# HGRN's recurrence with a tile of 128 tokens as one chunk

### Which function is being tuned?

```python
hq = silu(hq) * HG_DK ** -0.5
f = lb_h + (1.0 - lb_h) * sigmoid(hf)
log_f, k_in = log(f), 1.0 - f
# chunkwise, for each chunk of C tokens (any C gives the same o and S):
b = cumsum(log_f, axis=time)
A = einsum('td,sd,tsd->ts', q, k_in, exp(b_t - b_s) where s <= t)
o = A @ v + (q * exp(b)) @ S
S = S * exp(b_last)[:, None] + (k_in * exp(b_last - b)).T @ v
o = head_rmsnorm(o) * silu(gate)
```

### What does the change do?

A tile of 128 tokens is one chunk for the HGRN heads. The scan still restarts at token 64. A copy then takes the sums at tokens 63 and 127, and a subtraction takes the sum at token 63 off the first 64 tokens, so that all decays of a tile count from its middle. The mask is the whole causal triangle. The state is kept as it stands at the middle of the coming tile: its one decay per tile is the product of the tile's second half and the next tile's first half, which GpSimd multiplies into `stepS`. One update, decay and cast per tile are left; the cast alternates between two buffers. ScalarE's exponentials wait for the subtraction rather than the scan.

```diff
         lastP = [A(f"lastP{k}", [4, 2, 2], F32) for k in range(2)]
+        lastB = [A(f"lastB{k}", [2, 2, 2], F32) for k in range(2)]
+        stepS = A("stepS", [4], F32)
...
-            def decayed_hg(j, c):
-                g.wait_ge(v_Sh, 2 * j + c + 1)
-                last = lastP[j // 2 % 2][:, :, j % 2, c:c + 1]
-                g.tensor_tensor(out=Sh, in0=Sh, in1=last.broadcast_to([128, 4, 128]), op=ALU.mult).then_inc(g_Sh, 1)
+            def decayed_hg(j):
+                if j < 15:
+                    g.wait_ge(a_e1, (j + 1) // 2 * 2 + 2)
+                    if j >= 1:
+                        g.wait_ge(g_Sh, j)
+                    g.tensor_tensor(out=stepS, in0=lastP[j // 2 % 2][:, :, j % 2, 1],
+                                    in1=lastP[(j + 1) // 2 % 2][:, :, (j + 1) % 2, 0], op=ALU.mult).then_inc(g_step, 1)
+                    g.wait_ge(g_step, j + 1)
+                g.wait_ge(v_Sh, j + 1)
+                step = stepS if j < 15 else lastP[1][:, :, 1, 1]
+                g.tensor_tensor(out=Sh, in0=Sh, in1=bc_last(step, 128), op=ALU.mult).then_inc(g_Sh, 1)
...
-            def update_hg(j, c):
-                if c == 0:
-                    pe.wait_ge(v_ktmh, j + 1)
-                    pe.wait_ge(a_vph, j + 1)
-                    pe.wait_ge(v_Sr, j + 1)
-                else:
-                    pe.wait_ge(v_Sh, 2 * j + 1)
-                r = slice(64 * c, 64 * c + 64)
+            def update_hg(j):
+                pe.wait_ge(v_ktmh, j + 1)
+                pe.wait_ge(a_vph, j + 1)
+                pe.wait_ge(v_Sr, j + 1)
                 for h in range(4):
-                    mm = pe.matmul(PS4(RU)[:, h, :], lhsT=ktmh[r, h, :], rhs=vph[j % 2][r, h, :], start=True, stop=True)
-                mm.then_inc((p_u1, p_u2)[c], 1)
+                    mm = pe.matmul(PS4(RU)[:, h, :], lhsT=ktmh[:, h, :], rhs=vph[j % 2][:, h, :], start=True, stop=True)
+                mm.then_inc(p_u, 1)
 
             def out_hg(j):
                 pe.wait_ge(v_ATh, j + 1)
                 pe.wait_ge(v_t1r, j + 1)
-                pe.wait_ge(a_Sbh, 2 * j + 1)
+                if j >= 1:
+                    pe.wait_ge(a_Sbh, j)
                 for h in range(4):
                     pe.matmul(PS4(RO)[:, h, :], lhsT=vph[j % 2][:, h, :], rhs=ATh[:, h, :], start=True, stop=False)
-                    pe.matmul(PS4(RO)[:, h, 0:64], lhsT=Sbh[1][:, h, :], rhs=q_of(j, h)[:, 0:64], start=False, stop=False)
-                    mm = pe.matmul(PS4(RO)[:, h, 64:128], lhsT=Sbh[0][:, h, :], rhs=q_of(j, h)[:, 64:128], start=False, stop=True)
+                    mm = pe.matmul(PS4(RO)[:, h, :], lhsT=Sbh[j % 2][:, h, :], rhs=q_of(j, h), start=False, stop=True)
                 mm.then_inc(p_oh, 1)
...
                 out_ret(j)
-                update_hg(j, 0)
+                update_hg(j)
                 proj(*units[4])
...
                 out_hg(j)
-                update_hg(j, 1)
                 proj(*units[6])
...
-            def state_hg(j, c):
-                n = 2 * j + c
-                v.wait_ge((p_u1, p_u2)[c], j + 1)
-                if n >= 1:
-                    v.wait_ge(g_Sh, n)
-                    v.wait_ge(a_Sbh, n)
+            def state_hg(j):
+                v.wait_ge(p_u, j + 1)
+                if j >= 1:
+                    v.wait_ge(g_Sh, j)
+                    v.wait_ge(a_Sbh, j)
                 v.tensor_tensor(out=Sh, in0=Sh, in1=PS4(RU), op=ALU.subtract).then_inc(v_Sh, 1)
...
                 v.tensor_tensor_scan(out=B3[i % 2], data0=scanm[:, 0 if i < 16 else 1, :], data1=B2[i % 2], initial=0.0,
                                      op0=ALU.mult, op1=ALU.add).then_inc(v_scan, 1)
+                if i < 16:
+                    v.wait_ge(v_scan, i + 1)
+                    b3 = B3[i % 2].rearrange("p (h i c t) -> p h i c t", h=2, i=2, c=2)
+                    v.tensor_copy(out=lastB[i % 2], in_=b3[:, :, :, :, 63]).then_inc(v_ends, 1)
+                    v.wait_ge(v_ends, i + 1)
+                    b3 = B3[i % 2].rearrange("p (n c t) -> p n c t", n=4, c=2)[:, :, 0, :]
+                    mid = lastB[i % 2].rearrange("p h i c -> p (h i) c")[:, :, 0]
+                    v.tensor_tensor(out=b3, in0=b3, in1=bc_last(mid, 64), op=ALU.subtract).then_inc(v_mid, 1)
...
                 state_ret(j)
-                state_hg(j, 0)
+                state_hg(j)
                 gated_ret(j)
...
                     rotary(s, 1)
-                state_hg(j, 1)
                 gated_hg(j)
                 values_ret(s)
...
             def exp_f(i):
-                a.wait_ge(v_scan, i + 1)
+                a.wait_ge(v_mid if i < 16 else v_scan, i + 1)
                 if i < 16:
 
                     if i >= 4:
-                        a.wait_ge(g_Sh, 4 * (i // 2) - 4)
-                    ends = B3[i % 2].rearrange("p (h i c t) -> p h i c t", h=2, i=2, c=2)[:, :, :, :, 63]
-                    a.activation(out=lastP[i // 2 % 2][:, 2 * (i % 2):2 * (i % 2) + 2, :, :], in_=ends, func=AF.Exp)
+                        a.wait_ge(g_Sh, i // 2 * 2 - 2)
+                    a.activation(out=lastP[i // 2 % 2][:, 2 * (i % 2):2 * (i % 2) + 2, :, :], in_=lastB[i % 2], func=AF.Exp)
                 a.activation(out=B2[i % 2], in_=B3[i % 2], func=AF.Exp).then_inc(a_e1, 1)
...
-            def cast_hg(j, c):
-                a.wait_ge(g_Sh, 2 * j + c + 1)
-
-                if c == 1:
-                    a.wait_ge(p_oh, j + 1)
-                elif j >= 1:
+            def cast_hg(j):
+                a.wait_ge(g_Sh, j + 1)
+                if j >= 1:
                     a.wait_ge(p_oh, j)
-                a.activation(out=Sbh[c], in_=Sh, func=AF.Copy).then_inc(a_Sbh, 1)
+                a.activation(out=Sbh[(j + 1) % 2], in_=Sh, func=AF.Copy).then_inc(a_Sbh, 1)
...
                 if s % 2 == 0:
                     log_f(s)
-                cast_hg(j, 0)
                 if s % 2 == 0 and s < 16:
                     log_f(s + 1)
...
             def norm2(b, l):
                 t = first[b] + l
                 a.wait_ge(v_x1, t + 1)
+                if t == 0:
+                    a.wait_ge(g_ktm, NT)
...
-    masks[:, 1, :] = -1.0 * ((s <= t) & (s // 64 == t // 64))
+    masks[:, 1, :] = -1.0 * (s <= t)
```

More of the change, by code:

```diff
@@ L297, in build_nc @@
         a_Sbr = sem("a_Sbr")
-        p_u1 = sem("p_u1")
-        p_u2 = sem("p_u2")
+        p_u = sem("p_u")
+        v_ends = sem("v_ends")
+        v_mid = sem("v_mid")
+        g_step = sem("g_step")
         v_Sh = sem("v_Sh")
@@ L534, in _ @@
                     sp.dma_start(out=srp.rearrange("h p v -> p h v"), in_=Sr).then_inc(d_st, 16)
-                    sp.wait_ge(g_Sh, 32)
+                    sp.wait_ge(g_Sh, 16)
                     sp.dma_start(out=shp.rearrange("h p v -> p h v"), in_=Sh).then_inc(d_st, 16)
@@ L572, in _ @@
             g.memset(ones, 1.0).then_inc(g_init, 1)
-            g.memset(Sbh[1], 0.0).then_inc(g_init, 1)
+            g.memset(Sbh[0], 0.0).then_inc(g_init, 1)
             def stage(n):
@@ L633, in _ @@
                 decayed_ret(j)
-                decayed_hg(j, 0)
+                decayed_hg(j)
                 if s < NT:
@@ L639, in _ @@
                     rotated_k(s)
-                decayed_hg(j, 1)
                 normed_hg(j)
@@ L773, in update_ret @@
                 if j >= 1:
-                    pe.wait_ge(v_Sh, 2 * j)
+                    pe.wait_ge(v_Sh, j)
                 for h in range(4):
@@ L1054, in _ @@
             out_ret(15)
-            update_hg(15, 0)
+            update_hg(15)
             first_out_proj(2, 0)
@@ L1060, in _ @@
             out_hg(15)
-            update_hg(15, 1)
             h2_transposes(0, 1)
@@ L1076, in _ @@
             up_begin(5, 0, 256)
-            pe.wait_ge(v_Sh, 32)
+            pe.wait_ge(v_Sh, 16)
             for f in range(EARLY):
@@ L1119, in copy_ktmh @@
                 if j >= 1:
-                    v.wait_ge(p_u2, j)
+                    v.wait_ge(p_u, j)
                 v.tensor_copy(out=ktmh, in_=PST(T1)[:, 0:4, :]).then_inc(v_ktmh, 1)
@@ L1376, in _ @@
             residual(0, 1)
-            state_hg(15, 0)
+            state_hg(15)
             gated_ret(15)
             normed_residual(0, 1)
-            state_hg(15, 1)
             residual(0, 2)
@@ L1502, in copy_vph @@
                     a.wait_ge(p_oh, i - 1)
-                    a.wait_ge(p_u2, i - 1)
+                    a.wait_ge(p_u, i - 1)
                 a.activation(out=vph[i % 2], in_=PS4(bank_of[i, 6]), func=AF.Copy).then_inc(a_vph, 1)
@@ L1593, in _ @@
                     tanh_f(16)
-                    cast_hg(j - 1, 1)
+                    cast_hg(j - 1)
                     silu_q(16)
@@ L1626, in _ @@
             copy_vph(16)
-            cast_hg(14, 1)
+            cast_hg(14)
             def sample_cast(u):
@@ L1700, in _ @@
             norm2(0, 1)
-            cast_hg(15, 0)
             copy_h2T(0, 0)
```

### What did one profiled run look like?

How to read it: one execution, slowest core, us unless ns; L and a number is a source line. 1 busy time by engine, 2 the same in 40 slices (tenths; PEclk the granted TensorE clock), 3 DMA queues, 4 the chain that set the end, 5 groups by cost and what they waited for, 6 DMA issues and landing times.

```text
span 940.3 us, 18128 instructions; the slowest of 8 cores (936.4 to 940.3 us)
## 1 busy us (share of the span) xinstructions
PE 881.3 (94%) x5986; PEld 522.9 (56%) x5986; DVE 425.9 (45%) x634; ACT 445.7 (47%) x819; POOL 292.6 (31%) x307
## 2 busy tenths in 40 slices
PE   2558999999999999899999999999999999999996
PEld 2226666666676666565446544654456445644762
DVE  3372666767666666521125322541166225721512
ACT  4454877777777765442126411551254124521421
POOL 0020556555644454232005310441045103610220
PEclk9768999999999999899999999999999999999999
DMA  8982299999996007658466984589559955884693
GB/s 254 332 268 66 30 140 115 146 127 132 144 114 121 7 1 251 243 179 291 177 219 223 294 302 175 190 302 308 191 177 309 321 205 191 258 302 168 221 315 124
DMA packets 36989, 186.56 MB, mean 198 GB/s; under 512 B 4514, under 2 KB 6818, under 8 KB 22436
## 3 DMA queue, kind: packets, MB, share of 16 engines
q1 hardware_dynamic: 32020, 166.54, 53.4%
q0 software_dynamic: 4880, 18.88, 17.1%
HBM read 186.45 MB, written 36.70 MB: 237 GB/s over the span
## 4 chain that ended last, share of the span: by engine, by line
PE 73%; DMA 10%; ACT 5%; issue 5%; DVE 5%; POOL 1%; SPq 1%; DVEq 0%; ACTq 0%; POOLq 0%
PE ps L1029 25%; PE ps L1009 24%; PE ps L713 7%; DMA xt<-x 5%; PE ps L905 5%; PE ps L723 4%; DMA wf<-w_in 4%; PE ps L976 1%; DVE rt L1178 1%; PE ps L924 1%; POOL Sr L604 1%; PE ps L719 1%; PE ps L880 1%; PE ps L949 1%; DVE rt L1177 1%
## 5 line engine op out<-in xcount | busy, mean ns | idle before, releaser
L1029 PE MATMUL ps<-wring,aT 128*128 128x512 bf16 x1088 | 240.1, 379 | 0.0
L1009 PE MATMUL ps<-h2T,wring 128*128 128x384 bf16 (+1 forms) x1488 | 233.7, 317 | 0.0
L684 POOL TENSOR_TENSOR aT<-rl 128x384 bf16<-128x384 f32 (+1 forms) x96 | 83.7, 873 | 367.0 <-ACT rl L1686 366.5
L1009 PEld LDWEIGHTS ps<-h2T,wring 128*128 128x128 bf16 x1488 | 144.3, 98 | 81.5
L1029 PEld LDWEIGHTS ps<-wring,aT 128*128 128x128 bf16 x1088 | 106.0, 98 | 125.2
L1686 ACT ACTIVATE rl<-ps 128x384 f32<-128x384 f32 (+1 forms) x192 | 89.5, 471 | 142.5 <-PE ps L1009 138.3
L723 PE MATMUL ps<-win,ogT 128*128 128x512 bf16 x544 | 136.7, 398 | 15.7 <-ACT win L1452 8.2
L713 PE MATMUL ps<-ogT,win 128*128 128x256 bf16 x1024 | 126.0, 279 | 14.4 <-ACT win L1452 6.6
L713 PEld LDWEIGHTS ps<-ogT,win 128*128 128x128 bf16 x1024 | 99.6, 100 | 33.9 <-issue 19.8
L1339 DVE TENSOR_TENSOR aT<-rl 128x384 bf16<-128x384 f32 (+1 forms) x96 | 61.7, 646 | 115.0 <-ACT rl L1686 114.4
L723 PEld LDWEIGHTS ps<-win,ogT 128*128 128x128 bf16 x544 | 51.5, 101 | 79.5 <-issue 29.1
(11 more groups left out here) (153 smaller groups left out, 1109.0 us busy)
## 6 DMA issues: line engine op xcount, KB each, us to landing
wring<-wu_s SPq DMA_DIRECT2D x48, 1024.0 KB, 5.0
wring<-wd_s SPq DMA_DIRECT2D x48, 1024.0 KB, 9.4
wf<-w_in SPq DMA_DIRECT2D x16, 1024.0 KB, 12.0
xt<-x SPq DMA_DIRECT2D x17, 512.0 KB, 19.1
Xb<-x SPq DMA_DIRECT2D x17, 512.0 KB, 10.6
y<-Xb SPq DMA_DIRECT2D x17, 512.0 KB, 9.5
wu_s<-w_up POOLq DMA_DIRECT2D x8, 1024.0 KB, 23.9
wd_s<-w_down POOLq DMA_DIRECT2D x8, 1024.0 KB, 43.6
```

Of the source, the lines that this page charges most:

```text
L684: g.tensor_tensor(out=aT[:, f, 0:n], in0=rl[m % 4][:, 0:n], in1=rl[m % 4][:, 0:n], op=ALU.mult).then_inc(g_aT, 1)
L1009: mm = pe.matmul(ps[bank][:, 0:n], lhsT=wup[w % NR][:, kc, (f % 4) * 128:(f % 4 + 1) * 128], rhs=h2T[:, kc, 0:n], start=kc == 0, stop=kc == 7)
L1029: mm = pe.matmul(ps[2 * l + half], lhsT=aT[:, 4 * q + f, l * 128:(l + 1) * 128], rhs=wdn[w % NR][:, f, half * 512:(half + 1) * 512], start ...
```

### What were the times without the change?

| | |
|---|---|
| time, median of 3 runs | 943.59 us (941.35 to 1078.98) |
| profiled execution | 941.86 us |
| span in the trace, slowest core | 940.3 us (cores 936.4 to 940.3) |
| PE busy | 881.3 us, 94% |
| DVE busy | 425.9 us, 45% |
| ACT busy | 445.7 us, 47% |
| POOL busy | 292.6 us, 31% |
| the stretch from 70 to 340 us, in the mixing stage | PE 259.27 of 270 us, DVE 171.57, ACT 203.06, POOL 132.74; granted clock 0.99 |

### What was expected?

TensorE, nearly always busy, was taken to bound the mixing stage, with even steps waiting for VectorE's vp. Even steps +1.4 us, odd steps -2.6, hand-over to the MLP about -1.3: 2.5 us off, about 941 us, range 937 to 945.

### What happened to the run time?

New time over old: 1.0079, so slower.

The changed kernel takes 950.56 us (median; 948.57 to 1057.66), beside 942.47 us for the kernel before: a ratio of 1.0079, 95% interval 1.0059 to 1.0099. The highest time of each kernel is of a run in which the cores of one die had a lower granted clock than the others, and all ratios are of the other runs. The profiled execution took 948.57 us, its span is 947.0 us. TensorE's busy time fell from 881.3 to 871.5 us, and the time rose all the same.

A forecast was written before the change was run, and what follows sets the result against it.

The forecast's parts named there:

- TensorE's gain: Mixing stage, tiles 0 to 15: dropping each tile's second state update saves TensorE 0.33 us, 5.3 us over 16 tiles.
- Even steps keep none of it: In seven even steps TensorE waits 0.61 us for vp from VectorE's list, so only odd steps keep the gain.
- The price of the pair: VectorE, even steps: copy plus subtraction 0.55 us, 1.1 us for two; 0.68 us goes; vp 0.2 us later.
- The first pair partly hides: VectorE, even steps: the first copy and subtraction partly hide in the 0.8 us wait for ScalarE's exponentials.
- The sum: Whole kernel: even steps grow 1.4 us, odd shrink 2.6, hand-over to the MLP gives 1.3; 2.5 us off.
- The hand-over to the MLP: End of the mixing stage: with a cast and a state update fewer, it gives about 1.3 us.
- The other side: Even steps: at 1 us a pair plus the exponentials' delay, vp comes 1.2 us late; end at 948 us.

### Why was the prediction wrong?

The prediction was 941 us, 937 to 945, a slight gain; measured were 950.56 us, 1.0079 times the time before (1.0059 to 1.0099).

**The main cause.** Behind each scan the change puts a copy of eight elements and a half-wide subtraction on VectorE, a pair of operations. The scans of two tiles both stand in VectorE's list of every second step of the mixing stage, the even one, ahead of the retention values vp that TensorE's next projections wait for. In an even step vp comes 1.70 us later (10.25 us from the first scan to vp instead of 8.55), and the step grows from 19.60 to 21.46 us. Taking only the copy and the subtraction out of the changed kernel, which leaves the centring of the decays out, gives 7.92 us from the first scan to vp and 939.2 us in all, 0.9956 times the time before (0.9939 to 0.9974); adding only them to the kernel before gives 963.97 us, 1.0228 times.

**TensorE's gain: right in kind, too small.** The prediction put it at 0.33 us a tile, the distance of the second update's four matmuls to the next projection. Odd steps became 0.65 us shorter (18.30 to 17.65). From the HGRN output to the next projection it went from 0.89 to 0.46 us (212.23 to 213.12 before, 217.62 to 218.08 after), and from the retention output to the projection behind the first update from 0.87 to 0.67 us (206.82 to 207.69, 212.42 to 213.09). The remaining update had become cheaper too, and so had the outputs, which were taken to give nothing.

**Even steps keep none of it: right, but not only for the reason given.** The prediction said that TensorE waits for VectorE's vp there, so that what it saves becomes waiting. Without the copy and the subtraction that wait was gone, 0.61 us before, and yet the shortest full even steps were 19.44 us, 0.16 less than before, while the odd ones gained 0.65. TensorE waited 0.50 us for a bank that ScalarE frees (its logarithm of the retention sums), 0.31 us for a rotation's products and 0.33 us for the copy of q and k instead.

**The price of the pair: the step that failed.** It was estimated at 0.55 us, 1.1 us for both of an even step, by a half-wide operation with one input (0.42 us), and vp was to come 0.2 us later. By the timeline the first costs 0.81 us (1.95 from the scan's start to the next operation, beside 1.14) and the second 1.50 us (2.63 beside the scan's own 1.13), together 2.31 us; the state update that goes gives back 0.58 us by such distances (218.23 to 218.81), where the prediction took its 0.68. For the subtraction by itself 0.42 us was right: that is what the first one took. Two things were left out. Each of the two waits for the result ahead of it, and starts 0.10 to 0.11 us after that one's end, while operations that wait for nothing in this list start 0.07 to 0.09 us before it. And the second pair runs beside GpSimd's rotation of k: the copy takes 0.45 us instead of 0.17, the subtraction 0.83 instead of 0.42. When vp was moved ahead of the second scan, that subtraction came after the rotation, and took 0.43 us. The Trainium skill, in "SBUF — State Buffer" (Who interferes with whom), says that a VectorE instruction with two SBUF inputs contends with a GpSimd instruction that reads SBUF, for a pair of ports under an exclusive lock. The trace agrees for the subtraction, which has two such inputs: it ended at 226.17, only after the second half of the rotation at 225.90. The copy has one input and was slowed too: starting at 224.79, it ended at 225.24, as the first half did at 225.21.

**"The first pair partly hides": it does not.** The prediction let it hide in VectorE's wait for ScalarE's exponentials. But these wait for the subtraction, and VectorE's next product for them: it starts 3.81 us after the scan, beside 3.00 us without the pair (3.23 in the kernel before, which had a cast more ahead of the exponentials). That is the whole 0.81 us. With the first pair alone left in the changed kernel even steps were 20.27 us, 0.83 more than with none; the second adds 1.19. With pairs for which nothing waited, even steps were still 21.15 us where the clock held: VectorE's own time makes up 1.71 of the 2.02 us.

**The sum, mended.** On the mean of the eight cores the seven even steps were 11.4 us longer together (1.4 predicted) and seven odd ones 4.6 shorter (2.6 predicted for eight): 6.8 us. The spans of the cores grew by 6.4 us on the mean, the two profiled executions are 6.7 us apart and the medians 8.1. The hand-over to the MLP was to give 1.3 us; on the slowest cores, from the last retention sums to the last transposes of the hand-over, it took 14.55 instead of 14.90 us.

**The other side was named.** The prediction said that at 1 us a pair, with the exponentials' delay, vp would come 1.2 us late and the end be at 948 us. This is the mechanism that happened, with 1.15 us a pair on average and vp 1.70 us late. It had been left outside the range.

**What the new wait ahead of the HGRN sums is worth.** TensorE also waited 9.0 us in total ahead of the sums of squares for the norm of the HGRN output, as ScalarE's list stands still until the subtraction is done. With the first pair alone this wait was as long, 1.29 us a time instead of 0.50 without the pair, and it was nearly all of the 0.83 us that the first pair cost. In the changed kernel it is worth much less: when nothing waited for the pair it was back at 0.50 us, TensorE stood 2.10 us on vp instead of 1.53, and the even step was only 0.31 us shorter where the clock held. When ScalarE's list was reordered so that this wait vanished, the time rose to 965.29 us: the exponentials came later, and 23.7 us of waiting turned up at the rotation's products. Moving vp ahead of the second scan removed the wait on vp, and gave 961.98 us: the second pair then delayed the copy of q and k and the exponentials that the next step starts with. There the lower clock is much of the loss, since even steps took 21.82 us where it held and some 23.5 where it fell; in the reordered kernel it is not, with 22.83 us at a granted clock of 1.00 and mostly 22.83 below it. What binds is the length of the even step's chain through VectorE and ScalarE.

### What carries over to other kernels?

A saving on the busiest engine counts only in the steps where it doesn't wait; find those first, by the wait that ends last in each step, and price what the change adds to the list that this wait hangs on, even at a few hundred nanoseconds. Price a small dependent operation by start-to-start distances, with the waits between, and with its duration beside whatever GpSimd runs at that time, not by the duration of the nearest row of like size. And when several waits stand on one chain, the length of one says little of what its removal would give: take work out of the chain, since moving one wait away mostly shows the next.

### What did the runs show of the hardware that was not expected?

- Four matmuls on half of the rows cost more than four on all rows: from the last retention output to the next projection, with one group of four between, 0.47 us on 64 rows (207.22 to 207.69) and 0.28 us on 128 (212.81 to 213.09).
- Much the same waiting in longer pieces can cost TensorE its clock, but need not. In the changed kernel, behind waits of 1.29, 0.34 and 1.53 us in an even step, the granted clock stayed at 1.00, the 2.4 GHz level, and 16 matmuls took 1.91 us; on all eight cores the full even steps were 21.44 to 21.47 us long. With a pair for which nothing waits the waits were 0.50, 0.47 and 2.10 us. On the slowest core the clock fell behind them in five of seven even steps (in one, 0.55 over the next 3.4 us, the 16 matmuls in 3.28 us, the step 22.64 us long) and stayed at 1.00 in the other two (1.91 us, 21.15 us), a difference of 1.49 us. What decides between the two was not found.
- A wait on VectorE's own result costs some 0.2 us from start to start (0.10 to 0.11 us after the end instead of 0.07 to 0.09 before it). The Trainium skill, in "VectorE: DVE Perf Modes" (The DRAIN you can't avoid), reports that eight copies took the same time with a semaphore behind each as with one behind the last. The rows here, of operations that wait for the result ahead of them, do show a cost, and they decide for this kernel.
- Without the pair, waits on loads of x tiles told at once: ScalarE stood on them for up to 2.71 us in an even step (7.9 us in five waits on the slowest core), and TensorE behind it. The kernel before had such waits too (4.0 us in three), with 0.8 us of them passed on to TensorE.
